# Fourth layer's attention: a pair's probabilities are flipped three steps after its scores instead of two

**Profiler page.** How to read it: one execution, slowest core, us unless ns; L and a number is a source line. 1 busy time by engine, 2 the same in 40 slices (tenths; PEclk the granted TensorE clock), 3 DMA queues, 4 the chain that set the end, 5 groups by cost and what they waited for, 6 DMA issues and landing times.

```text
span 1709.6 us, 24660 instructions
## 1 busy us (share of the span) xinstructions
PE 1636.6 (96%) x8997; PEld 1376.0 (80%) x8997; DVE 1127.0 (66%) x1799; ACT 943.7 (55%) x1529; POOL 124.2 (7%) x174
## 2 busy tenths in 40 slices
PE   8999999999899997999999799999999998899999
PEld 7886888888688886888887478888888887578887
DVE  5855766677675667766667466667766674667665
ACT  5554655557665556555566565556555564665554
POOL 0601000000000001000003310000000000410000
PEclk9998999999999999999999899999999998899999
DMA  9332455574344644656464035655465674026652
GB/s 318 124 123 99 148 181 188 183 263 141 109 157 164 220 148 148 203 166 216 169 242 148 1 109 189 218 168 195 159 216 165 229 234 140 1 79 217 199 169 99
DMA packets 216788, 283.91 MB, mean 166 GB/s; under 512 B 8330, under 2 KB 152714, under 8 KB 216714
## 3 DMA queue, kind: packets, MB, share of 16 engines
q1 hardware_dynamic: 216712, 282.93, 49.6%
HBM read 281.81 MB, written 1.09 MB: 165 GB/s over the span
## 4 chain that ended last, share of the span: by engine, by line
PE 54%; DVE 5%; ACT 2%; POOL 1%; issue 0%; ACTq 0%; DVEq 0%
PE banks L988 19%; PE banks L989 10%; PE banks L760 7%; PE banks L761 6%; PE banks L762 6%; PE banks L1311 1%; PE banks L1344 1%; PE banks L1324 1%; DVE ring_lo L350 1%; PE banks L2939 1%; DVE ffn_down_lo L1109 0%; DVE residual L582 0%; DVE layer L1376 0%; PE banks L2526 0%; ACT ring_hi L342 0%
## 5 line engine op out<-in xcount | busy, mean ns | idle before, releaser
L988 PE MATMUL banks<-act_both,ring_hi 128*128 128x512 f32 x2112 | 750.0, 396 | 3.3 <-DVE act_both L622 1.8
L989 PE MATMUL banks<-act_both,ring_lo 128*128 128x256 f32 x2112 | 591.6, 280 | 0.0
L988 PEld LDWEIGHTS banks<-act_both,ring_hi 128*128 128x128 f32 x2112 | 396.4, 188 | 100.8 <-issue 3.5
L989 PEld LDWEIGHTS banks<-act_both,ring_lo 128*128 128x128 f32 x2112 | 396.5, 188 | 5.0
L1104 DVE TENSOR_TENSOR ring_lo<-weight_slots,ring_hi 128x1024 fp32r<-128x1024 f32 x240 | 283.4, 1222 | 61.4 <-ACT ring_hi L1059 61.0
L350 DVE TENSOR_TENSOR ring_lo<-weight_slots,ring_hi 128x1024 fp32r<-128x1024 f32 (+4 forms) x150 | 182.4, 1229 | 96.4 <-ACT ring_hi L342 94.3
L1059 ACT ACTIVATE ring_hi<-weight_slots 128x1024 fp32r<-128x1024 f32 x240 | 239.3, 1045 | 0.1
L1073 ACT ACTIVATE normed<-banks 128x512 f32<-128x512 f32 x132 | 79.0, 598 | 287.5 <-PE banks L989 287.5
L760 PE MATMUL banks<-ffn_down_hi,ffn_hidden_hi 128*128 128x512 f32 x528 | 207.5, 393 | 0.5 <-DVE ffn_down_lo L1109 0.2
L761 PE MATMUL banks<-ffn_down_lo,ffn_hidden_hi 128*128 128x512 f32 x528 | 206.8, 392 | 0.0
L762 PE MATMUL banks<-ffn_down_hi,ffn_hidden_lo 128*128 128x512 f32 x528 | 205.8, 390 | 0.0
(11 more groups left out here) (380 smaller groups left out, 1923.2 us busy)
## 6 DMA issues: line engine op xcount, KB each, us to landing
weight_slots<-in_ffn_w SPq DMA_DIRECT2D x44, 1024.0 KB, 6.6
weight_slots<-in_ffn_w_gate SPq DMA_DIRECT2D x44, 1024.0 KB, 5.4
weight_slots<-in_ffn_w_up SPq DMA_DIRECT2D x44, 1024.0 KB, 8.0
weight_slots<-in_ffn_w_down SPq DMA_DIRECT2D x88, 512.0 KB, 8.4
weight_slots<-in_ffn_w SPq DMA_DIRECT2D x44, 512.0 KB, 8.4
weight_slots<-in_ev_w_in SPq DMA_DIRECT2D x6, 2048.0 KB, 12.2
weight_slots<-in_od_w_in SPq DMA_DIRECT2D x5, 2048.0 KB, 12.1
weight_slots<-in_ab_w_in SPq DMA_DIRECT2D x4, 2048.0 KB, 11.2
```

Source lines behind the costliest of these rows:

```text
L988: pe.matmul(bank, k.hi(n)[:, q, :], k.act_both[:, q], start=q == 0, stop=False, skip_group_check=True)
L989: return pe.matmul(bank[:, 0:S], k.lo(n)[:, q, :], k.act_hi[:, q, :], start=False, stop=q == KD - 1, skip_group_check=True)
```

**Old kernel.**

| what | value |
|---|---|
| median of 3 runs | 1713.22 us (1711.17 to 1715.6) |
| profiled execution, own time | 1711.54 us |
| its span | 1709.6 us |
| mean granted TensorE clock | 0.981 |
| TensorE busy (PE) | 1636.6 us, 96% |
| VectorE busy (DVE) | 1127.0 us, 66% |
| ScalarE busy (ACT) | 943.7 us, 55% |
| GpSimd busy (POOL) | 124.2 us, 7% |
| the flips of this layer (L1324, 72 of them) | first start 1451.1, last 1507.5 us |

**Computes.**

```python
def nsa_mixer(z, ...):
    ...
    o_cmp = jnp.einsum('bgrsc,bcgd->bsgrd', p_cmp, v_c)            # 15 compressed keys
    ...
        lg = jnp.einsum('bgrqd,bgqnkd->bgrqnk', qi, kg) * scale + bias
        p = jax.nn.softmax(lg, axis=(-2, -1))
        return jnp.einsum('bgrqnk,bgqnkd->bqgrd', p, vg)           # o_slc
    ...
    o_win, _ = banded_attention(q, qk_norm(kvs(zkw), k_gains[2]), kvs(zvw).astype(f32), NSA_WINDOW, cols)
    gate = jax.nn.sigmoid(zg.astype(f32)).reshape(B_, S, G, R, 3)
    out = gate[..., 0:1] * o_cmp + gate[..., 1:2] * o_slc + gate[..., 2:3] * o_win

# second_block, layer 1:
z = h @ cd_w_in[o]
o_c = swa_mixer(z[..., :CD_SWA_COLS], ...)
o_d = nsa_mixer(z[..., CD_SWA_COLS:], ...)
x = x + jnp.concatenate([o_c, o_d], axis=-1) @ cd_w_out[o]
```

**Patch.**

`Attention` gets an argument `lag`, the number of steps from a pair's scores to its flips where a pair stands alone in its group. Its default is 2, as before; the fourth layer gives 3. Everything that hangs on `flip_step` moves with it: the flips, the copies of the flipped heads, the products with the values, the rounding of the finished tiles, and the number of steps. The steps of the output product's parts, the splitting of its weights and the number of homes stay.

```diff
     def __init__(self, k, ctx, pairs, first_tile, base=None, banks=(4, 5, 6, 7), started=(), values_in=None,
-                 homes=None):
+                 homes=None, lag=2):
...
-        self.LAG = 2 if self.G == 1 else 3
+        self.LAG = lag if self.G == 1 else 3
...
         cd.att = Attention(k, ctx, cd.pairs(), 0, cd.base, banks=(4, 7, 5, 6), started=(cd.placed.after(5),),
-                           values_in=cd.vblk_made.after(1), homes=homes)
+                           values_in=cd.vblk_made.after(1), homes=homes, lag=3)
```

**Forecast.** TensorE was taken to wait on VectorE in the first steps and to be the limit itself later. Terms -0.4 + 0.2 + 1.7 = +1.5 us on 1713.22 gave 1714.7 us, range 1711 to 1719.

**Effect.** The edit hardly moved the run time (+0.3%).

The changed kernel took 1717.78 us (median of 10 runs, 1716.83 to 1722.91) where the kernel before took 1713.34 (median of 10 beside it): 1.003 of the time, 95% interval 1.0020 to 1.0041. It is slower by 4.4 us.

A forecast was written before the change was run, and what follows sets the result against it.

The forecast's parts named there:

- no change that counts: Whole kernel: +1.5 us, 0.1% of 1713.22, within the spread of three runs; chance 0.86 of staying within 0.3%.
- wait of step 6: Output product's part 0 in step 6 needs a tile finished about when TensorE arrives; about 0.2 us lost.
- gain of the first steps: Step 2: VectorE's 0.47 us copy of the first flipped pair moves one step later, leaving the chain; 0.4 us gained.
- wait of step 12: Output product's part 4 in step 12 needs pair 7's tile; TensorE stands some 1.7 us.
- added drain step: The extra step at the attention's end is filled with parts 5 to 7 and costs nothing by itself.
- strongest way to slower: After step 12's stall, a clock like 0.80 costs another 4 to 5 us, giving 1719.5; slower by over 0.3%: chance 0.09.

**Why the prediction was right in its range and too low in its sum.**

The changed kernel took 1717.78 us, 1.003 of the time before (1.0020 to 1.0041). The prediction said 1714.7 us, 1711 to 1719, and "no change that counts" as likeliest. The range of 8 us held by its width: the sum was +1.5 us, 4.4 were measured, and a change whose interval leaves out 1.000 is not "no change that counts".

The main cause of the loss is in the stretch from the last pair's scores to the end of the output product, which grew from 19.49 to 23.17 us in one trace of the changed kernel and to 24.68 in another. Two things make up the 3.68: a wait of 1.82 us for a tile that now comes one step later than the product part that reads it, and 1.86 us of one pair's flips and values that moved there. Behind the last scores TensorE had six flips and eight matmuls of values more to do, 1.9 us of busy time. In one of the two traces the wait was followed by a lower clock, 1.5 us more. With the wait of step 6 and the gain of the first steps, both below, the pieces without that clock make about 4 us, within the 3.4 to 7.0 of the interval.

**The wait of step 12: right.** The prediction counted 1.7 us, from the rows of ScalarE's copy, exponentials and tile copy and VectorE's remainder (its own terms, 3.0 less 1.4, make 1.6); 1.82 was measured, in three traces of three. With the six later pairs alone at the new distance, putting this part one step later took the kernel from 1716.53 to 1711.32 us; in the traces of the two 2.95 us went, the wait and the lower clock behind it, less a new wait of 0.5 us.

**The wait of step 6: right in kind, too small.** The prediction had part 0 of the output product meet its tile with about 0.2 us lost; 0.62 and 0.38 were measured in two traces of the changed kernel.

**The added drain step: the step that failed.** The prediction said it "is filled with parts 5 to 7 and costs nothing by itself". The parts fill it, but they were to be done anyway, so what is pushed behind them makes the end later. Apart from the wait of step 12 TensorE waits there for 0.7 us alone, in both kernels, so one more pair's flips and values cost what they last, 1.86 us. That would be no loss if the same work had come off a full stretch. It came off the first steps, where TensorE waits for VectorE: there its wait before the sparse branch's flips grew from 2.7 to 5.5 us. When only pairs 6 to 11 got the new distance, the same work came off a full stretch, the part up to the last scores was 1.8 us shorter, and with the part of step 12 one step later as well the kernel took 1711.32 us against 1712.73 (0.9980 to 1.0003 of the time). With that part one step later and all pairs at the new distance it took 1716.18 (1.0003 to 1.0028).

**The gain of the first steps: right in size, and not safe.** The prediction took 0.4 us for the copy that leaves the chain. In the four traces with the old distance in the first pairs, the flips behind step 4's scores, which wait for VectorE, start 21.08 to 21.10 us after the first biased scores. With the new distance they start 20.67 and 20.76 us after them in two traces, 0.3 to 0.4 earlier, and 21.03 and 21.05 in two others, at a granted clock of 0.67 against 0.72 in the second ten microseconds. In those two the stretch up to the last scores took 54.57 and 54.59 us, against 52.94 before; in the other two it took 52.63, and 52.21 at a higher clock. In the third ten microseconds of the layer's attention the four traces with the old distance there show 0.83, the four with the new one 0.67, 0.67, 0.83 and 1.00. The two at 0.67 are also the two that reached the layer last, at 1450.80 and 1451.30 us. Whether the greater distance makes the low clock likelier is open.

**The strongest way to slower: it is there, and smaller.** The prediction feared a lower clock behind the stall of step 12, 4 to 5 us. Behind the wait, the clock fell in two of three traces with the 1.82 us wait, to 0.83 over ten microseconds, and cost 1.5 us; in the five traces without that wait it stayed at 1.00 there.

**Homes.** That with six homes the biases now wait for a flip of the same step was not in the prediction. VectorE has five such waits up to the last scores of the changed kernel, 5.5 us in all, and none before. For pairs 6 to 11 they cost nothing that shows: with the greater distance for these pairs alone and no tile wait but one of 0.5 us the kernel is as fast as before. What they cost in the first six pairs no run separates from the rest. With all pairs at the new distance and three parts later the layer's attention grew by 2.07 us, which the moved pair (1.9), a wait of 0.5 us and the gain of 0.3 to 0.4 already make up. More homes were not tried.

**What to carry to other kernels.**

A greater distance between the stages of a pipeline takes work out of the first steps and puts it behind the last; it is worth what the work cost where it was, and costs what it lasts where it goes, so ask of both places which engine is full. Move with it whatever stands at fixed steps and reads the later stage's results, or it turns into a new wait. Where the distance has to grow, a step without the shifted stage in a full stretch makes the move free, as it did here from pair 6 on, once the part that read the late tile had moved too. Free is all that it was: no kernel with the greater distance was shown to be faster than the one before.

**What the runs showed of the hardware that was not expected.**

A stand of 1.82 us in a TensorE that had been at the full clock for over 20 us was followed, within about a microsecond, by matmuls at starts 0.43 us apart instead of 0.23 in two traces of three; the next run of them, 5 us behind the wait, was back at 0.23. In the third trace the clock stayed at 1.00. So the same wait costs 1.8 us in one execution and 3.3 in another.

The front part of one and the same program ran at a granted clock of 0.67 in one execution and of 0.72 and then 1.00 in another, 54.59 against 52.21 us. The Trainium skill, "TensorE: Matmul & The Clock Gate", Part 1, says of the slow matmuls at a kernel's start that their number differs from run to run of the same kernel. The two traces of the changed kernel show a like difference some 1460 us into the kernel, which is not the place that the page speaks of. A single trace is therefore no measure of a difference of two microseconds, unless the stretches are set side by side with their clock.
